# A shorter chain to the first expert, two expert blocks loaded before the mixer's last part, two more block slots

## The edit

Order of work: the square sums of the second norm are taken in two halves, each behind its half of the output projection. The router's logits are formed with the 32 router columns as the held operand and 256 tokens streaming, in four partial sums that a second small matmul adds. The four best are marked by `match_replace` instead of a counted running sum. The copy of the residual through SBUF and its later matmuls go: `residual` writes it straight into the PSUM sums. The row of the final norm's gains is made in the last expert, the list of extra experts in the last two. The first expert's `up` starts when the first half of its tokens is gathered. Loads: blocks 0 and 1 go to areas of their own and are asked for before the RWKV heads finish; two more slots take the `down` blocks of expert 20 ahead of block 4, and the stream passes over these two when it comes to expert 20. The ring itself still has eight slots.

```diff
+AHEAD = 5
...
-        RWKV_WORDS = 19488
+        RWKV_WORDS = 18464
         ra = Area(WORDS - RWKV_WORDS, WORDS)
-        assert WORDS - RWKV_WORDS >= after_rwkv_inputs
+        early_at = WORDS - RWKV_WORDS - 2 * 4096
+        assert early_at >= after_rwkv_inputs
+        first_blocks = Area(early_at, WORDS - RWKV_WORDS)
+        first_blocks = [first_blocks.take(4096) for _ in range(2)]
...
+        ma, mb_ = Area(big0 + 4096, early_at), Area(WORDS - RWKV_WORDS, WORDS)
+        h2T = mb_.take(KD, L)
+        mb_.take(2048)
+        after_cat = mb_.take(4096)
+        held = [mb_.take(4096) for _ in range(2)]
...
+        ring_start = first_blocks + [slots[0], after_cat, slots[2], slots[4]] + [xT.rearrange("p k t -> p (k t)"), h2T.rearrange("p k t -> p (k t)")]
+        ring = [arena[:, ap.offset:ap.offset + 4096] for ap in ring_start] + held
+        result = ring[0][:, 0:2 * D].rearrange("p (a b) -> p a b", a=2)
...
-        def ring_at(m, i, s):
+        def ring_at(m, i, s, past=False):
 
             q = PER * i + s
-            return q % RING, m * 3 + q // RING
+            r, used = q % RING, q // RING
+            here = isinstance(m, int) and m == AHEAD
+            if here and q in (4, 5):
+                return RING + q - 4, 0
+            if r in (4, 5) and (here or past):
+                used -= 1
+            return r, m * 3 + used
 
         def extra_at(j, s):
 
...
+            def load_slot(r, e, s):
+
+                src = gu_k[bass.ds(e, 1), s, :, :] if s < 4 else dn_k[bass.ds(e, 1), s - 4, :, :]
+                sp.dma_start(ring[r], src.rearrange("a p c -> p (a c)")).then_inc(ring_full[r], 16)
+
             for n in range(4):
                 if n == 2:
+                    sp.wait_ge(ssq_ready, 1)
+                    for q in range(2):
+                        load_slot(q, 0, q)
                     sp.wait_ge(rw_in, 8)
                 s = place["out", n][0]
...
+            sp.dma_start(bdn[BD, 0:D], a["moe_b_down"][0]).then_inc(late_in, 16)
+
+            for q in range(2, PER * GROUP):
                 r, used = q % RING, q // RING
+                if q == 4:
+                    for x in range(2):
+                        load_slot(RING + x, AHEAD * GROUP, 4 + x)
                 if used:
                     sp.wait_ge(ring_free[r], used)
                 elif r in (4, 5):
...
                 elif r == 6:
                     R.emptied(sp, "n2")
-                    sp.wait_ge(h2_ready, 1)
-                    R.emptied(sp, "xk0")
-                    R.emptied(sp, "xk1")
+                    sp.wait_ge(h2_scaled, KD)
+                    R.arrived(sp, "xk0")
+                    R.arrived(sp, "xk1")
                 elif r == 7:
-                    R.arrived(sp, "m5")
-                    R.arrived(sp, "fg")
-                    R.emptied(sp, "hk0")
-                    R.emptied(sp, "hk1")
+                    R.arrived(sp, "hk0")
+                    R.arrived(sp, "hk1")
                 load_slot(r, q // PER, q % PER)
-            with sp.Fori(1, E // GROUP) as m:
+            def load_group(m, past=False):
+
                 for i in range(GROUP):
                     for s in range(PER):
-                        r, used = ring_at(m, i, s)
-                        sp.wait_ge(ring_free[r], used)
-                        load_slot(r, m * GROUP + i, s)
+                        r, used = ring_at(m, i, s, past)
+                        if r < RING:
+                            sp.wait_ge(ring_free[r], used)
+                            load_slot(r, m * GROUP + i, s)
+
+            with sp.Fori(1, AHEAD) as m:
+                load_group(m)
+            load_group(AHEAD)
+            with sp.Fori(AHEAD + 1, E // GROUP) as m:
+                load_group(m, True)
...
+            act.activation(small[:, 44:45], Cb(C_ONE)[:, 0:1], ACT.Ln)
             R.arrived(act, "m5")
             for half in range(2):
                 rows = slice(64 * half, 64 * half + 64)
                 step(act.copy(m5h[rows, :], pair("m5")[rows, 512 * half:512 * half + 512]))
-            R.drained("m5", act.copy(m5r[0:E, :], pair("m5")[0:E, :]))
-            R.arrived(act, "fg")
-            R.drained("fg", act.copy(fgr, pair("fg")))
+            R.drained("m5", act.copy(m5r[BD, :], pair("m5")[BD, :]))
             R.emptied(act, "n2")
             inverse_root(r2, r2).then_inc(root_ready, 1)
-            R.arrived(act, "xk0")
-            R.drained("xk0", act.copy(xk[:, 0, :], pair("xk0")))
-            R.arrived(act, "xk1")
-            R.drained("xk1", act.copy(xk[:, 1, :], pair("xk1")))
             for k in range(KD):
                 act.wait_ge(h2_scaled, k + 1)
-                ins = act.activation(h2T[:, k, :], h2T[:, k, :], ACT.Identity, bias=mod[:, 24 + k, 0:1])
-            ins.then_inc(h2_ready, 1)
-
+                act.activation(h2T[:, k, :], h2T[:, k, :], ACT.Identity, bias=mod[:, 24 + k, 0:1]).then_inc(h2_ready, 1)
...
+            act.wait_ge(rt_max, 1)
+            act.activation(rt1, rt1, ACT.Exp).then_inc(rt_exp, 1)
             R.arrived(act, "hk0")
             R.drained("hk0", act.copy(by_parity(h2k[:, 0, :]), in_pairs(pair("hk0"))))
             R.arrived(act, "hk1")
             R.drained("hk1", act.copy(by_parity(h2k[:, 1, :]), in_pairs(pair("hk1"))))
-            act.wait_ge(rt_max, 1)
-            act.activation(rt1, rt1, ACT.Exp).then_inc(rt_exp, 1)
+            act.activation(small[:, 44:45], Cb(C_ONE)[:, 0:1], ACT.Sigmoid)
 
...
-            for j in range(8):
-                step(dve.tensor_scalar(dg[:, j, :], Cb(C_ID), mod[:, 40 + j, 0:1], None, ALU.mult))
...
                 R.drained(f"w{i}", ins)
-            settle()
-            R.emptied(dve, "w1")
-            R.emptied(dve, "w0")
-            dve.tensor_tensor(sq2, flat(xT), flat(xT), ALU.mult).then_inc(squares_ready, 1)
+                settle()
+                R.emptied(dve, f"w{i}")
+                half = flat(xT[:, 4 * i:4 * i + 4, :])
+                dve.tensor_tensor(sq2[:, 4 * L * i:4 * L * i + 4 * L], half, half, ALU.mult).then_inc(squares_ready, 1)
...
+            step(dve.memset(wide[:, :, E:], LOWEST))
             R.arrived(dve, "rt")
-            R.drained("rt", dve.tensor_tensor(lgt, pair("rt", 64).rearrange("p (a b) -> p a b", a=2), rbb.unsqueeze(1).to_broadcast([P, 2, E]), ALU.add))
-            R.emptied(dve, "rt")
+            R.drained("rt", dve.tensor_copy(partial, pair("rt", L)))
+            R.arrived(dve, "rs")
+            R.drained("rs", dve.tensor_tensor(lgt, pair("rs", 64).rearrange("p (a b) -> p a b", a=2), rbb.unsqueeze(1).to_broadcast([P, 2, E]), ALU.add))
...
+            step(dve.memset(top8[:, :, TOPK:8], LOWEST))
             bce = lambda c: c.to_broadcast([P, 2, E])
             dve.tensor_tensor(rt1, lgt, bce(top8[:, :, 0:1]), ALU.subtract).then_inc(rt_max, 1)
-            run(dve.tensor_tensor(rt2, lgt, bce(top8[:, :, 3:4]), ALU.is_gt))
-            run(dve.tensor_tensor(rt3, lgt, bce(top8[:, :, 3:4]), ALU.is_equal))
-            run(dve.tensor_reduce(small[:, 30:32], rt2, mybir.AxisListType.X, ALU.add))
-            run(dve.tensor_scalar(small[:, 30:32], small[:, 30:32], -1.0, float(TOPK), ALU.mult, ALU.add))
-
-            run(dve.tensor_copy(rt4, rt3))
-            src, dst = rt4, spos
-            for sh in (1, 2, 4, 8, 16):
-                step(dve.tensor_tensor(dst[:, :, sh:E], src[:, :, sh:E], src[:, :, 0:E - sh], ALU.add))
-                run(dve.tensor_copy(dst[:, :, 0:sh], src[:, :, 0:sh]))
-                src, dst = dst, src
-            run(dve.tensor_tensor(src, src, bce(small[:, 30:32].unsqueeze(2)), ALU.is_le))
-            run(dve.tensor_tensor(rt3, rt3, src, ALU.mult))
-            dve.tensor_tensor(rt2, rt2, rt3, ALU.add).then_inc(mask_ready, 1)
+            settle()
+            for i in range(2):
+                step(dve.match_replace(out=left[:, i, :], in_to_replace=top8[:, i, :], in_values=wide[:, i, :], imm_value=-LOWEST))
+            settle()
+            dve.tensor_tensor(rt2, left[:, :, 0:E], lgt, ALU.not_equal).then_inc(mask_ready, 1)
             dve.wait_ge(mask_ready, 1)
             dve.tensor_copy(msk3.rearrange("p a (r e) -> p a r e", r=3), rt2.unsqueeze(2).to_broadcast([P, 2, 3, E])).then_inc(mask_ready, 1)
...
-            cd = cand[0:96, :]
-            lastc = C[:, C_IOTA, :]
-            R.arrived(dve, "cnd")
-            R.drained("cnd", dve.tensor_scalar(cd[:, 0:1], pair("cnd", 1)[0:96, :], lastc[0:96, 66:67], None, ALU.is_gt))
-            R.arrived(dve, "idx")
-            R.drained("idx", dve.tensor_copy(cd[:, 1:2], pair("idx", 1)[0:96, :]))
-            R.emptied(dve, "idx")
-            dve.tensor_scalar(onehot[0:96, :], lastc[0:96, 0:EXTRA], cd[:, 1:2], cd[:, 0:1], ALU.is_equal, ALU.mult).then_inc(onehot_ready, 1)
-            R.arrived(dve, "lst")
-            step(dve.tensor_copy(ints[:, 0:1], pair("lst", 1)))
-            step(dve.tensor_copy(ints[:, 8:8 + EXTRA], pair("lst", 64)[:, 16:16 + EXTRA]))
```

(267 more changed lines are left out.)

51 lines of the change are left out of this document (10 added, 41 removed).

## What the kernel has to compute

```python
xl = xl + mod_l[2] * mixer_output(fl, gla_l, rw_l, ssd_l, p)
hl = modulate(rmsnorm(xl, norm2_g[i]), mod_l[3], mod_l[4])
xl = xl + mod_l[5] * moe(hl, p)
...
def moe(h, p):
    logits = (t @ p['router_w'] + p['router_b']).astype(jnp.float32)
    top_v, top_i = lax.top_k(logits, TOP_K)
    probs = jax.nn.softmax(top_v, axis=-1)
    gates = jnp.einsum('nk,nke->ne', probs, jax.nn.one_hot(top_i, N_EXPERTS, dtype=probs.dtype)).astype(t.dtype)
    for e in range(N_EXPERTS):
        gu = t @ p['moe_w_gu'][e] + p['moe_b_gu'][e]
        glu, lin = jnp.split(gu, 2, axis=-1)
        glu = jnp.minimum(glu, SWIGLU_LIMIT)
        lin = jnp.clip(lin, -SWIGLU_LIMIT, SWIGLU_LIMIT)
        act = glu * jax.nn.sigmoid(SWIGLU_ALPHA * glu) * (lin + 1.0)
        y = y + gates[:, e:e + 1] * (act @ p['moe_w_down'][e] + p['moe_b_down'][e])
...
return rmsnorm(xl, final_norm_g)
```

## Where the time went without the edit

| what | value |
|---|---|
| time, median of 3 runs | 1421.5 us (1420.64 to 1423.4) |
| time of the profiled execution | 1421.48 us |
| its span in the profile | 1419.7 us |
| PE (TensorE matmul) busy | 1301.7 us, 92% |
| DVE (VectorE) / ACT (ScalarE) busy | 384.7 us / 242.2 us |
| weight blocks of the experts | 192 of 2048.0 KB each |
| bytes moved in all | 453.80 MB, mean 320 GB/s |
| `cat_ready`: the queue's first loads of the expert stage | at 435.92 us |

### Profiler output for the unedited kernel

The page is one execution under the profiler, slowest core; times in us unless marked ns, Lnnn a source line. Parts: engine busy times, 40 slices in busy tenths (PEclk is TensorE's granted clock), DMA queues, the critical chain, the costliest instruction groups (busy, mean ns, idle before and its releaser), DMA issues.

```text
span 1419.7 us, 21465 instructions
## 1 busy us (share of the span) xinstructions
PE 1301.7 (92%) x9114; PEld 612.7 (43%) x9114; DVE 384.7 (27%) x939; ACT 242.2 (17%) x460; POOL 49.8 (4%) x81
## 2 busy tenths in 40 slices
PE   5999999878789799999999999999999999999997
PEld 2555566567678633333333333333333333333332
DVE  0214527855434312111211121112111211112112
ACT  2332212443322301110110010011010011001001
POOL 0001100241100000000000000000000000000000
PEclk9999999989999699999999999999999999999999
DMA  9463520100106599999999999999999999999995
GB/s 389 183 245 138 201 104 1 60 2 4 63 4 280 214 420 427 427 426 427 426 428 428 428 427 427 428 427 428 427 428 427 428 428 428 427 427 427 426 427 224
DMA packets 33471, 453.80 MB, mean 320 GB/s; under 512 B 3744, under 2 KB 4000, under 8 KB 4352
## 3 DMA queue, kind: packets, MB, share of 16 engines
q1 hardware_dynamic: 33408, 452.86, 76.1%
HBM read 451.79 MB, written 1.05 MB: 319 GB/s over the span
## 4 chain that ended last, share of the span: by engine, by line
PE 46%; DMA 17%; DVE 3%; issue 1%; ACT 1%; DVEq 0%; SPq 0%
PE PS L1756 44%; DMA arena<-in_moe_w_gu 17%; PE PS L2519 1%; DVE arena L1678 1%; DVE arena L1684 1%; DVE arena L1681 1%; PE PS L2510 1%; ACT arena L1010 0%; DVE arena L1677 0%; DVE arena L1585 0%; ACT arena L1085 0%; DVE arena L1749 0%; ACT L764 0%; DVEq L255 0%; DVE arena L1613 0%
## 5 line engine op out<-in xcount | busy, mean ns | idle before, releaser
L1756 PE MATMUL PS<-arena 128*64 128x512 f32 (+10 forms) x8730 | 1250.0, 425 | 77.1 <-DMA arena<-in_ada_first 17.5
L1756 PEld LDWEIGHTS PS<-arena 128*64 128x64 f32 (+5 forms) x8730 | 568.8, 149 | 705.3 <-issue 613.0
L1677 DVE TENSOR_SCALAR arena<-PS 128x256 f32<-128x256 f32 x64 | 38.6, 603 | 522.3 <-PE PS L1756 522.3
L1036 ACT ACTIVATE arena<-arena 128x256 f32<-128x256 f32 x64 | 26.7, 418 | 491.1 <-DVE arena L1677 491.1
L1704 DVE TENSOR_TENSOR arena<-PS,arena 128x512 f32<-128x512 f32 x32 | 22.2, 692 | 219.3 <-PE PS L1756 219.3
L1046 ACT COPY arena<-PS 128x256 f32<-128x256 f32 x32 | 11.9, 373 | 288.7 <-PE PS L2510 288.7
L2519 PE MATMUL PS<-arena 128*128 128x128 f32 x128 | 26.2, 286 | 29.9 <-DVE arena L1684 29.9
L1678 DVE TENSOR_SCALAR arena<-PS 128x256 f32<-128x256 f32 x64 | 39.0, 610 | 0.0
L2519 PEld LDWEIGHTS PS<-arena 128*128 128x128 f32 x128 | 14.5, 141 | 56.1 <-DVE arena L1684 30.8
L1441 DVE COPY arena<-PS 128x384 f32<-128x384 f32 (+2 forms) x48 | 23.1, 488 | 56.2 <-PE PS L1756 56.2
L1188 DVE SCALAR_TENSOR_TENSOR arena<-PS,arena 128x255 f32<-128x255 f32 (+5 forms) x68 | 32.7, 481 | 13.4 <-ACT arena L800 11.1
(11 more groups left out here) (249 smaller groups left out, 416.4 us busy)
## 6 DMA issues: line engine op xcount, KB each, us to landing
arena<-in_moe_w_gu SPq DMA_DIRECT2D x128, 2048.0 KB, 27.7
arena<-in_moe_w_down SPq DMA_DIRECT2D x64, 2048.0 KB, 30.2
arena<-in_ada_rest SPq DMA_DIRECT2D x16, 1024.0 KB, 7.5
arena<-in_w_in SPq DMA_DIRECT2D x5, 2048.0 KB, 8.2
arena<-in_ada_first SPq DMA_DIRECT2D x4, 2048.0 KB, 14.9
arena<-in_w_out SPq DMA_DIRECT2D x4, 1024.0 KB, 6.2
arena<-in_tokens SPq DMA_DIRECT2D x1, 2048.0 KB, 21.4
arena<-in_consts SPq DMA_DIRECT2D x1, 1536.0 KB, 31.9
```

Of the source, the lines that this page charges most:

```text
L1036: act.activation(sgm[:, 256 * half:256 * half + 256], glu[:, 256 * half:256 * half + 256], ACT.Sigmoid, scale=ALPHA).then_inc(sig_ready, 1)
L1677: dve.tensor_scalar(by_rest(glu), of_half(0), LIMIT, None, ALU.min).then_inc(glu_ready, 1)
L1756: ins = pe.matmul(out, lhsT, rhs, start=start, stop=stop, skip_group_check=skip)
```

## Forecast, written ahead of the run

The prediction took the weight stream, not TensorE, to bound the kernel. Earlier restart 13 plus fewer blocks 9.8 minus added end work 2.9 made about 20 us saved: 1401.5 us, range 1396 to 1408.

## On the chip

The kernel now needs 1.6% less time.

| | before | after |
|---|---|---|
| time, median | 1422.45 us (1420.64 to 1425.51, 4 runs) | 1399.68 us (1395.88 to 1403.34, 4 runs) |
| ratio after / before | | 0.9838, 95% interval 0.9805 to 0.987 |
| profiled execution, time / span | 1421.48 / 1419.7 us | 1395.88 / 1394.1 us |

The change saves 23 us, 18.5 to 27.7 by the interval.

A forecast was written before the change was run, and what follows sets the result against it.

The forecast's parts named there:

- What bounds: Over the experts, the weight stream sets the end at 427 GB/s, 4.91 us a block; TensorE waits 14.0 us in all.
- The earlier restart: Before the first expert: its start at about 477.5 instead of 490.70 us, so the weight stream restarts about 13 us earlier.
- the logits: Router, behind the RWKV heads: following the normalised blocks one by one, ready near 464 to 465 us instead of 473.
- the selection: Choice of the best four: simpler marking and the extra-expert list left for later bring it about 6 us further forward.
- the transposes with their copies: Between selection and gather: the second half of the token transposes and copies takes back some 2 us.
- from the start of the gather to the first expert: The gather (5.74 us) stays, four small matmuls in its middle; the first copy hides behind its second half.
- Two blocks fewer: Weight stream after the restart: ten instead of eight blocks resident, all landed by then, saving 9.8 us.
- the early blocks alone: Loads ahead of the first expert: moving blocks 0 and 1 alone gives nothing beyond filling the ten resident blocks.
- The work added at the end: Last experts: final-gain matmuls and the extra-expert list add 2.9 us.
- The final gains: Last expert: eight final-gain matmuls add 1.9 us, two thirds of the 2.84 us that 24 records take.
- the list of extra experts: Moved to the end of the kernel, it adds about 1 us there.
- The way to end slower: Held blocks delay block 4 and the first expert stalls, eating the restart and more: 1426 us; chance of slower 0.04.

## Afterwards

### Why the prediction was right, and which of its sizes were off

The main cause of the saving: the weight queue, which sets the end of the kernel at 427 to 428 GB/s, no longer stands idle between the RWKV heads and the first expert, and has two blocks fewer to bring after that. From the end of the heads to the last up block it took 957.1 us before and 931.1 after. 17.8 us of these 26.0 are the earlier first use of a block (59.0 to 41.2 us behind the heads), the other 8.2 the two blocks that two more slots hold. Kernels with parts of the change alone bear this out: the shorter chain alone, without the early loads and the slots, took 941.5 us for this part, 15.6 less than before, and the early loads and the slots together the other 10.4. With the chain made 16.5 us longer by added work of no use, this part grew by 19.4 us (the median time by 16.1); with the two slots alone taken away it grew by 13.2 (the median time by 10.5), of which 2.5 came from a later first use.

- **What bounds.** The prediction held that the stream, and not TensorE, sets the end, since TensorE waits for blocks late in it. This held: its waits for gate-and-up blocks fell from 14.0 to 7.7 us and did not vanish, so there was room, and the queue moved 427 to 428 GB/s as before. From the first use to the last up block it took 898.1 us for the 182 blocks still to be asked for before, and 889.9 for 180 after, 4.93 and 4.94 us a block. The 4.91 us of the prediction are the same within 1%.
- **The earlier restart, forecast as 13 us, was too small.** Counted from the end of the heads the first use came 17.8 us earlier in the profile of the changed kernel. The steps: the logits came 9.1 us earlier (37.2 to 28.1 us behind the heads; forecast 8 to 9), the selection 16.5 (47.5 to 31.0; forecast 14 to 15), the transposes with their copies took back 0.9 where 2 were forecast, from the start of the gather to the first expert 1.2 came off (6.4 to 5.2 us; forecast about none), and the first block itself was used up 1.0 us faster (4.2 to 3.2 us; not in the forecast), 0.4 of which is the first expert's selection, now transposed back behind it. Part of the 17.8 us is TensorE's clock, which the prediction had left as the old rows showed it. Before, TensorE stood still for 6.05 us waiting for the normalised blocks, and the granted clock read 0.81, 0.50 and 0.89 in the three stretches of 15 us from 455 to 500 us; after the change it read 1.00 in all three. 16 transposes had taken 3.65 us, two lots of 8 now took 1.07 each. The Trainium skill, "TensorE: Matmul & The Clock Gate" (section "Part 1: The HAM clock gate"), has the array run at half or at full clock by how busy it was; the two levels agree with the 0.50 here, behind the wait of 6.05 us, and the 1.00 after. In three kernels with the same chain (the slots taken away, the early loads taken away, or both) the first use came 15.3 to 16.2 us earlier than before instead of 17.8, and the difference lies where the clock was lower: from the start of the logits to the gather 9.2 us at 1.00 and 10.3 at 0.81 to 0.82, from there to the first use 8.4 us at 1.00 and 9.9 to 10.1 at 0.83 to 0.85. So up to 2.5 us of this term went with the clock from one execution to the next, and that the profile of the changed kernel had 1.00 throughout is luck: it is of the fastest of four executions. How the missing 4.8 us divide between the clock and the order of the work was not tried.
- **Two blocks fewer, forecast as 9.8 us, gave 8.2 in the profile, and only together with the early loads.** The prediction said that ten blocks should have landed by the restart because two come early, and that the early blocks alone give nothing. The first was narrowly missed: at the first use, at 474.23 us, the queue had moved 16.63 of the 17.17 MB asked for behind the heads (eight blocks and 0.39 MB of biases), so the last of the ten landed about 1.3 us later (an estimate at 427 GB/s), most of the 1.6 us that are missing. The second was borne out: with the slots taken away, the early loads gave nothing over the shorter chain alone (1410.14 against 1410.11 us). With the early loads taken away instead, the slots gave only 2.1 us over the shorter chain alone (939.5 against 941.5 from the end of the heads to the last up block), because the queue was then still bringing what fits ahead when the first expert started. Together they give 10.4. Two parts that each move two blocks are worth two blocks, not four.
- **The work added at the end, forecast as 2.9 us, cost 3.3.** The final gains took 2.1 us inside the last `down`, the list of extra experts 0.6, and the last scatter started 0.6 later. What that last wait comes from stays open.
- **The way to end slower** that was named, held blocks delaying the first expert, did not come: from 465 to 560 us the profile shows no wait of TensorE for a block.
- **The sum.** 13 + 9.8 - 2.9 made 20 us and 1401.5 us; measured were 23 us (18.5 to 27.7) and 1399.68. The two profiles lie 25.6 us apart, but 2.9 of those arose in the RWKV heads, whose end moved by up to 5.9 us between executions of the changed kernel and its four variants (433.02 to 438.90 us); they cannot be put down to the change. In the rest, 22.7 us, the terms were off in both directions: 4.8 us too little for the restart, 1.6 too much for the blocks, 0.4 too little for the work at the end. The sum is nearer than its largest term partly because these offset each other.

### What to carry to other kernels

When a stream of weights sets the end, count from the moment it may start: what it can bring ahead, when the consumer first frees a slot, and how many blocks are left after that. Shortening the consumer's start and bringing blocks ahead gain only up to the later of the two, so weigh them together: here the early loads alone gave nothing, the slots alone 2 us, both 10. In the profile of the changed kernel the two moments nearly meet: the first use comes 41.2 us behind the heads, and what was brought ahead has landed about 1.3 us later. By this estimate a still shorter chain would gain next to nothing by itself; it was not tried. A chain of small matmuls is priced at the clock that the new order will have, not at the one of the old rows, and where executions differ in that clock, as a range.

### What was not expected

- The changed kernel and the three with the same chain but other loads (early loads and slots undone together, slots undone, early loads undone) reached the first use 41.2, 42.8, 43.7 and 43.7 us behind the heads. Up to the start of the logits all four took 23.6 us, at a granted clock of 1.00. From there to the first use the changed kernel kept 1.00; the kernel with both undone fell to 0.83 from the gather on; the other two read 0.81 to 0.85 from the logits on. Why the clock stayed up in the one and fell in the others, with the same order of work, is open.
- 23 operations of VectorE, 16.5 us of waiting by the trace, put the first use 20.1 us later in the profiled execution (61.3 against 41.2 us behind the heads). TensorE's clock read 0.50 while it waited and 0.64 from the gather to the first use, which took 4.2 us more than at 1.00.
